# Two difference buffers for the HGRN2 decay levels of a hybrid decoder step, and another order of levels, gates and projections

## The edit

Four things are edited.

1. `D1v` becomes a pair, the second buffer at 2048 of the scratch region `U`, where the transposed queries and keys of group B have been used up. GpSimd's differences of level i wait for the exponentials of level i-2 instead of i-1. `HCD` and `sqo`, two buffers of the tail, move up in `U` to make room.
2. `query_gates` stands ahead of `copy_out` of ticket 15 and of `copy_up_sample` on ScalarE, and `query_bound` ahead of `latent_qk` on VectorE.
3. The levels stand earlier among the tickets on PE, ACT and DVE: the last (level 7) now before ticket 29, where it stood behind ticket 32.
4. The end of group D is cut into `end_decay`, `end_product`, `hgrn`, `turn_sample_gates` (all ahead of tickets 32 and 33) and `turn_end`, `end_keys`, `end_state`, `mix` (behind them).

```diff
-        HCD = cut(U, 2048, 2, 2 * H, HD)
-        sqo = cut(U, 3072, 2, 2 * H, HD)
+        HCD = cut(U, 3072, 2, 2 * H, HD)
+        sqo = cut(U, 4224, 2, 2 * H, HD)
...
-        D1v = cut(actf, 4 * H * NT, H, SEQ)
+        D1v = [cut(actf, 4 * H * NT, H, SEQ), cut(U, 2048, H, SEQ)]
...
-                    if i:
-                        pool.wait_ge(sem("level_exp"), l * len(LEVELS) + i)
+                    if i > 1:
+                        pool.wait_ge(sem("level_exp"), l * len(LEVELS) + (i - 1))
...
+            def end_decay(l):
+
+                act.wait_ge(sem("levels_done"), l + 1)
+                for h in range(H):
+                    last = act.activation(E1v[:, h, :], FD[:, h, 0:SEQ], ACT.Exp, scale=-1.0, bias=FD[:, h, SEQ - 1:SEQ])
+                last.then_inc(sem("end_exp"), 1)
...
+            def end_keys(l):
+
+                act.wait_ge(sem("end_turned"), l * 2 + 2)
+                for i in range(2):
+                    last = act.copy(KE[:, i], bank(2 + i, P, H, DK))
+                last.then_inc(sem("end_copied"), 1)
...
                 softmax_divide(l, 0, K_BMUL)
+                query_bound(l)
                 latent_qk(l)
-                query_bound(l)
+                query_gates(l)
                 latent_qk_rows(l)
-                query_gates(l)
                 level(l, 0)
+                level(l, 1)
+                level(l, 2)
                 softmax_shift(l, 1, A_SCALE, K_AADD)
-                level(l, 1)
+                level(l, 3)
                 softmax_divide(l, 1, None)
                 memory_inputs(l)
-                level(l, 2)
+                level(l, 4)
                 memory_scan(l)
-                level(l, 3)
+                level(l, 5)
+                level(l, 6)
                 memory_weights(l)
-                level(l, 4)
+                level(l, 7)
                 memory_keys(l)
-                level(l, 5)
+                hgrn(l)
                 bound_gates(l, 0)
                 memory_heads(l)
-                level(l, 6)
-                level(l, 7)
+                end_product(l)
                 bound_gates(l, 1)
-                hgrn(l)
+                mix(l)
...
                 turn_qk(l)
+                level(l, 0)
                 project(l, tk(S_MQK, 2), tk(S_MV, 0))
-                level(l, 0)
+                level(l, 1)
                 turn_qk_sample(l)
```

More of the change, by code:

```diff
@@ L829, in level_exp @@
                 if half > 1:
-                    dv, ev = (v.rearrange("p h (n r s) -> p (h n) r s", r=2, s=half) for v in (D1v, E1v))
+                    dv, ev = (v.rearrange("p h (n r s) -> p (h n) r s", r=2, s=half) for v in (D1v[i % 2], E1v))
                     act.activation(ev[:, :, 0, :], dv[:, :, 0, :], ACT.Exp, scale=-1.0)
@@ L833, in level_exp, with copy_sample_gates @@
                 else:
-                    act.activation(E1v, D1v, ACT.Exp)
+                    act.activation(E1v, D1v[i % 2], ACT.Exp)
                     act.drain()
-                    act.activation(D1v, D1v, ACT.Exp, scale=-1.0).then_inc(sem("level_exp"), 1)
+                    act.activation(D1v[i % 2], D1v[i % 2], ACT.Exp, scale=-1.0).then_inc(sem("level_exp"), 1)
+            def end_decay(l):
[3 more added lines that the diff above has]
+                last.then_inc(sem("end_exp"), 1)
+            def copy_sample_gates(l):
+                act.wait_ge(sem("end_turned"), l * 2 + 1)
+                for i in range(3):
+                    last = act.copy(SM[0:DEC, i], bank(4 + i, DEC, H, DK))
+                last.then_inc(sem("end_copied"), 1)
[3 more added lines that the diff above has]
+                    last = act.copy(KE[:, i], bank(2 + i, P, H, DK))
+                last.then_inc(sem("end_copied"), 1)
             def output_gates(l, o):
@@ L884, in _ @@
                 copy_pairs(l, 1, (6, 7))
-                level_exp(l, 3)
+                level_exp(l, 6)
                 copy_out(l, tk(S_DI, 1), tk(S_CO, 0))
                 memory_weights(l)
-                level_exp(l, 4)
+                level_exp(l, 7)
                 copy_out(l, tk(S_CO, 0), tk(S_CO, 2))
-                level_exp(l, 5)
-                copy_out(l, tk(S_CO, 2), tk(S_DG, 0))
+                end_decay(l)
                 output_gates(l, 0)
-                level_exp(l, 6)
-                copy_out(l, tk(S_DG, 0), tk(S_DG, 1))
-                level_exp(l, 7)
+                copy_out(l, tk(S_CO, 2), tk(S_DG, 1))
+                copy_sample_gates(l)
                 copy_out(l, tk(S_DG, 1), tk(S_DG, 2))
+                end_keys(l)
                 output_gates(l, 1)
[L899 to L909, removed]
                 act.wait_ge(sem("row_squares"), l * 4 + 3)
@@ L1349, in hgrn, with mix @@
                 last.then_inc(sem("end_ready"), 1)
+            def mix(l):
                 output_gates(l)
@@ L1842, in hgrn, with turn_end @@
                     for h in range(H):
-                        turn(bank(4 + i, DEC, H, DK)[:, h, :], src[:, h, SEQ:NT], P)
+                        last = turn(bank(4 + i, DEC, H, DK)[:, h, :], src[:, h, SEQ:NT], P)
+                last.then_inc(sem("end_turned"), 1)
+            def turn_end(l):
                 pe.wait_ge(sem("end_ready"), l + 1)
@@ L2025, in _ @@
                 scores(l, 1)
-                project(l, tk(S_MV, 1), tk(S_MV, 3))
-                level(l, 1)
-                project(l, tk(S_MV, 3), tk(S_DI, 0))
+                project(l, tk(S_MV, 1), tk(S_MV, 2))
+                level(l, 2)
+                project(l, tk(S_MV, 2), tk(S_MV, 3))
+                level(l, 3)
+                project(l, tk(S_MV, 3), tk(S_MV, 4))
                 turn_probs(l, 1)
-                level(l, 2)
+                project(l, tk(S_MV, 4), tk(S_DI, 0))
+                level(l, 4)
                 project(l, tk(S_DI, 0), tk(S_DI, 1))
```

44 lines of the change are left out of this document (25 added, 19 removed).

## The computation

```python
y = x + 0.5 * swiglu_1(rmsnorm(x))
(a_cq, a_ckv, a_kr, b_q, b_k, b_v, c_q, c_k, c_v, c_i, c_f, c_o,
 d_q, d_f, d_i, d_g) = split(rmsnorm(y) @ w_in)
# A: latent attention (cached pages for the samples), B: dilated window attention, C: mLSTM
# D: HGRN2, per head (128 keys, 64 values):
lf  = logaddexp(log_sigmoid(d_f), log(lb) + log_sigmoid(-d_f))
kin = (1 - lb) * sigmoid(-d_f);  q = silu(d_q) * 128 ** -0.5
B   = cumsum(lf);  dec[t, s] = exp(B[t] - B[s]) for s <= t
o   = (sum_k q[t,k] * dec[t,s,k] * kin[s,k]) @ d_i
S1  = sum_s kin[s] * exp(B[-1] - B[s]) * d_i[s]
y = y + concat(o_a, o_b, o_c, rmsnorm(o) * silu(d_g)) @ w_out
y = y + 0.5 * swiglu_2(rmsnorm(y))
```

## Baseline

| | |
|---|---|
| median of 3 runs | 1953.93 us (1951.99 to 1957.06) |
| profiled execution, its own time | 1961.99 us |
| its span, first to last instruction | 1960.4 us |
| TensorE busy | 1677.5 us (86%) |
| VectorE busy | 769.1 us (39%) |
| ScalarE busy | 325.7 us (17%) |
| GpSimd busy | 235.5 us (12%) |
| mean granted TensorE clock | 0.913 |
| SwiGLU matmuls, first projection (line 1632) | 636.0 us |

### Profiler output for the unedited kernel

One profiled execution on the slowest core, in us unless ns is written; L12 is line 12 of the kernel. 1 busy time (PEld: TensorE's weight loads), 2 busy tenths in 40 slices (PEclk: granted clock), 3 DMA queues, 4 the chain that ended last, 5 costly groups with the idle time before them and its releaser, 6 DMA issues.

```text
span 1960.4 us, 25417 instructions
## 1 busy us (share of the span) xinstructions
PE 1677.5 (86%) x8942; PEld 1354.5 (69%) x8942; DVE 769.1 (39%) x1403; ACT 325.7 (17%) x854; POOL 235.5 (12%) x307
## 2 busy tenths in 40 slices
PE   4999989976878368999979999899767863799998
PEld 3888867655666157888858888576665651688887
DVE  3444114653456343442124431175434645334411
ACT  1000002421545100000000000033224531000000
POOL 2000001222312310000000000012222322100000
PEclk9999999987789579999989999999777985899999
DMA  6875533320701437786548855232124024568742
GB/s 211 300 255 189 148 107 122 98 66 7 222 2 33 154 110 232 245 291 169 165 154 272 274 161 153 86 126 70 47 93 137 2 87 129 161 203 275 256 129 81
DMA packets 232153, 295.15 MB, mean 151 GB/s; under 512 B 10264, under 2 KB 215240, under 8 KB 228328
## 3 DMA queue, kind: packets, MB, share of 16 engines
q1 hardware_dynamic: 221128, 191.63, 32.2%
q0 software_dynamic: 10912, 102.08, 15.2%
HBM read 287.43 MB, written 73.33 MB: 184 GB/s over the span
## 4 chain that ended last, share of the span: by engine, by line
PE 75%; issue 10%; DVE 5%; POOL 2%; POOLq 2%; DVEq 1%; ACT 1%; DMA 1%; SPq 0%; ACTq 0%
PE bank L1632 32%; PE bank L1649 16%; PE bank L1670 8%; PE bank L1994 3%; PE bank L1676 3%; PE bank L1824 2%; POOLq L604 2%; PE bank L1606 2%; PE bank L1930 2%; DMA h_T<-in_cache_swa_k 1%; PE bank L1666 1%; DVE h_T L1044 1%; PE bank L1949 1%; PE bank L1872 1%; PE bank L1975 1%
## 5 line engine op out<-in xcount | busy, mean ns | idle before, releaser
L1632 PE MATMUL bank<-h_T,ring 128*128 128x264 f32 x2816 | 636.0, 390 | 27.9 <-DVE h_T L1044 27.9
L1632 PEld LDWEIGHTS bank<-h_T,ring 128*128 128x128 f32 x2816 | 540.6, 192 | 123.7 <-issue 29.9
L1649 PE MATMUL bank<-act_T,ring 128*128 128x264 f32 x1408 | 313.9, 386 | 0.0
L1649 PEld LDWEIGHTS bank<-act_T,ring 128*128 128x128 f32 x1408 | 267.5, 190 | 45.8
L1670 PE MATMUL bank<-ring,h_T 128*128 128x256 f32 (+2 forms) x512 | 162.9, 476 | 9.2 <-DVE h_T L1044 9.2
L1051 DVE TENSOR_SCALAR sg<-sg 128x264 f32<-128x264 f32 x88 | 26.2, 298 | 363.8 <-ACT sg L683 363.8
L1053 DVE RECIPROCAL sg<-sg 128x264 f32<-128x264 f32 x88 | 158.6, 1803 | 6.5
L1930 PE MATMUL bank<-wuk,TM 128*128 128x288 f32 x512 | 148.5, 437 | 0.0
L1670 PEld LDWEIGHTS bank<-ring,h_T 128*128 128x128 f32 x512 | 102.2, 204 | 62.1 <-issue 52.6
L1064 DVE SCALAR_TENSOR_TENSOR x_T<-bank,x_T 128x264 f32<-128x264 f32 x48 | 20.7, 432 | 301.3 <-PE bank L1649 259.4
L683 ACT ACTIVATE sg<-bank 128x264 f32<-128x264 f32 x88 | 34.3, 390 | 627.3 <-PE bank L1632 627.3
(11 more groups left out here) (390 smaller groups left out, 1488.9 us busy)
## 6 DMA issues: line engine op xcount, KB each, us to landing
ring<-in_w_gate SPq DMA_DIRECT2D x44, 1024.0 KB, 7.3
ring<-in_w_up SPq DMA_DIRECT2D x44, 1024.0 KB, 9.6
ring<-in_w_down SPq DMA_DIRECT2D x64, 704.0 KB, 6.4
out_s_swa_k<-in_cache_swa_k POOLq DMA_DIRECT2D x16, 2047.0 KB, 10.0
out_s_swa_v<-in_cache_swa_v POOLq DMA_DIRECT2D x16, 2047.0 KB, 15.2
ring<-in_w_in SPq DMA_DIRECT2D x16, 1024.0 KB, 6.3
ring<-in_w_in SPq DMA_DIRECT2D x16, 512.0 KB, 4.4
ring<-in_w_out SPq DMA_DIRECT2D x8, 768.0 KB, 5.5
```

The costliest lines, as they stand in the source:

```text
L1632: last = pe.matmul(bank(2 * q + g, P, NT), w[:, g, c, q * P:(q + 1) * P], h_T[:, c, :], start=(c == 0), stop=(c == KC - 1))
L1649: last = pe.matmul(bank(4 + m % 2, P, NT), w[:, c, :], act_T[:, c, :], start=(c == 0), stop=(c == FT - 1))
```

## Expected

TensorE's waits for the levels' products, paid twice through the clock, were taken to bound the kernel. 24.7 - 5.0 + 8.1 - 2.5 = 25.3 us a layer; 1953.9 - 50 = 1904 us, range 1889 to 1926.

## On the chip

| | before | changed |
|---|---|---|
| median | 1952.96 us (1951.65 to 1957.06) | 1907.01 us (1906.07 to 1908.4) |
| profiled execution, span | 1961.99, 1960.4 us | 1906.47, 1904.9 us |
| mean granted TensorE clock | 0.913 | 0.927 |

A forecast was written before the change was run, and what follows sets the result against it.

The forecast's parts named there:

- The waits between levels go, and everything behind T moves with it: Main forecast: level waits mostly go, all behind the last ticket follows; 20 to 30 us a layer, chance 0.68.
- S to T: From the end of the latent attention scores to the last ticket's end: 72.6 us instead of 97.3, gain 24.7.
- Work: TensorE's work between the latent scores' end and the last ticket's end, after the change: 61.8 us.
- Waits: TensorE's remaining waits in that stretch: 2.0 us before level 3, 0.6 before level 4, 5.0 before level 7.
- Clock: Clock falling behind the wait before level 7: 1.7 us more for the level, 1.5 for the ticket behind it.
- Ahead of S: Before the latent scores' end: 2.4 us wait for keys, level 1's 2.05 and its 0.5 wait; loss 5.0.
- Behind T: From the last ticket's end to the gather of sample 4: 19.8 us instead of 27.9, gain 8.1.
- Contention: VectorE's level products slowed by GpSimd's differences, 1.10 us instead of 0.68: six levels at 0.42, 2.5 us subtracted.
- Second rival: Levels' exponentials wait behind ticket copies on ScalarE; a layer gains only 8 to 20 us, 1914 to 1938; chance 0.19.
- Nothing: Rival: GpSimd's queue and gathers up to the first maximum don't move with the last ticket; 1954 us, chance 0.04.
- Slower: Rival: clock falls at the 2.0 us wait before level 3 and stays at half; 1976 to 1996 us, chance 0.04.

The follow-up runs named there:

- e8: The edits of e1, e3 and e5 together on the changed kernel, leaving the new order of levels among tickets; 1899.39 us, 0.9712.
- e6: Changed kernel with query gate late, level 7's exponentials ahead of ticket 28's copy, level 3's ahead of the scores', level 0's behind ticket 17's copy; 1881.48 us.
- e2: The kernel before with two difference buffers and the buffer moves they need, nothing else of the change; 1954.28 us, 0.9991.
- e5: Changed kernel with tickets 32 and 33 ahead of group D's values and samples' turns again, on TensorE and in ScalarE's copies; 1909.3 us, 0.9754.
- e1: Changed kernel with one difference buffer again, GpSimd's differences of level i waiting for the exponentials of level i-1; 1907.69 us, 0.9748.
- e4: Changed kernel with level 7's exponentials on ScalarE ahead of ticket 28's copy and the memory weights; 1893.39 us, 0.9671.
- e10: The changed kernel again without any edit, as neighbour of e9; 1906.79 us, 0.9745.
- e7: The edits of e6 and e5 together on the changed kernel; 1879.2 us, 0.9603.
- e3: Changed kernel with the query gate and its bound behind the latent norm again, as before; 1898.99 us, 0.9707.
- e9: Changed kernel with nine extra 128x256 matmuls on TensorE in the wait before level 7, results thrown away; 1900.59 us, 0.9712.

## Review

### Why the prediction was right, point by point

- **The waits between levels go, and everything behind T moves with it: shown.** e8, with the order and without the buffer, the early gate and the late tickets, keeps all of the gain. From T to the gather to the first maximum the distances are those forecast: 19.8 and 31.6 us. The drain in front of the maximum held its length.
- **S to T, forecast 72.6, measured 74.1.** Its three terms can be told apart with e6. Work: 61.8 forecast, 60.9. Waits: 7.6 forecast (2.0, 0.6, 5.0), 8.05 (2.18, 0.89, 4.97). Clock: 3.2 forecast, 66.05 - 60.90 = 5.15. The clock was mis-sized, and in place more than in size. At level 7 it cost 1.7 + 0.2, where 1.7 + 1.5 were put. At level 3 nothing was put, because a 2.12 us wait had left it full in the earlier trace rows; it cost 1.4 there (3.45 - 2.05) and 0.2 at the ticket behind. And 1.2 (3.24 - 2.05) and 0.5 (4.12 - 3.62) were lost at level 6 and ticket 28, where TensorE does not wait at all.
- **Ahead of S, forecast a loss of 5.0, measured 8.0 and 6.6.** The 2.4 us wait came out as 2.44, level 1's as 0.66 for 0.5. Left out was the clock: the turn 2.19 for 1.53 and the ticket 8.09 for 7.03, together 1.7. 2.44 + 2.05 + 0.66 + 1.7 = 6.9. In the first layer 1.1 us more lie ahead of the turn (79.6 us from the mixer's start instead of 76.1, of which 2.4 are the wait). They are the mixer's first ticket, 14.03 us instead of 12.97, ahead of everything that was edited; in the second layer it took 14.26 and 14.30, and in the first layer of e2, in the old order, 14.50. So they are no effect of the change, and against e2 the loss is 6.4 and 6.7.
- **Behind T, forecast a gain of 8.1: 8.1 in the first layer, 7.9 in the second.** The number came out, the path only in part, and that is luck. The sum goes from T to the copy of the state, and from its start 11.8 us on to the gather. The copy does start at T + 8.0; the eight turns took 1.09 us at the full clock, not 1.91, and ScalarE's copy of the last ticket, 0.85, was left out. But the copy no longer releases the store. GpSimd issues the seven gathers behind T until 481.24, 9.7 us that the prediction did not price (it looked at their transfers alone), and the store goes out 2.56 us behind the start of the copy instead of 1.10. The 11.8 holds because the stores then follow each other faster, 9.26 us from the state's store to the gather instead of 10.71; why was not found. So it is in both layers of each kernel with the changed tail (2.5 to 2.6, and 9.2 to 9.6), and with e5's tail it is as before (1.10 to 1.12, and 10.8 to 12.0). Nor is the 8.1 all due to the tail's edit: e5 shows that with the tickets first T comes 3.9 us earlier and the gather moves by -1.0 and +1.2. Even so it follows T by 5.2 and 2.9 us less than before. The work moved ahead of T was put at 4.5 in S to T; by e5 it is 3.9, the lower bound, since all of it ran at the full clock there.
- **Contention, 2.5 us subtracted as if all lay on the path: too much.** VectorE's second product took 1.10 to 1.12 us at levels 1, 3 and 4, and 0.68 or 0.69 at levels 2, 5 and 6. 0.42 us each at the three that TensorE waits for is at most 1.3 a layer, and it is already inside their waits. The Trainium skill (GPSIMD Engine Reference, 1 Specifications) has GpSimd and VectorE share the memory interface, with contention where a VectorE instruction has two SBUF inputs. The trace agrees: these three products have GpSimd's differences beside them (403.84 to 407.02 for level 3). Two runs move them. In e1, with one buffer, the differences fall beside levels 2, 5 and 6 too, and the same products take 1.11, 1.09 and 1.09 us; in e6 they end ahead of level 3's (398.91), and it takes 0.68. The surplus covers other misses: at the gather the first layer gains 25.3 + 2.5 - 1.5 (S to T) - 3.0 (ahead of S) = 23.3, which is what the milestones show; the second gains 25.6.
- **The base of the sum was one execution, and a long one.** The milestones of before are those of its profiled execution, 9 us above its median. Against e2, the old order in an execution near its median, the gains at the gather are 21.4 and 24.9 us, together 46.3, where 50.6 were put. From S to T they are 21.0 and 23.9 for 24.7, behind T 6.8 and 7.6 for 8.1, and ahead of S the loss is 6.4 and 6.7 for 5.0. These misses come to 9.3 us in two layers, and the 5.0 subtracted for contention hide about half of them.
- **The second buffer** was costed at nothing, GpSimd being 5 us ahead of use. e1 and e2 show that it is worth nothing, from both sides.
- **Second rival, the waits move instead of going:** one such meeting was foreseen, before level 7. Undone it is worth 14.3 us (e4), and with those at the turn and at level 3 some 25 (e6). So it is true in kind: of the 75 us that e6 gains (1957.0 - 1881.5), the changed kernel has 50 (1956.6 - 1906.8, e10) and leaves 25 in waits of its own making. In size it stayed within the forecast.
- **"Nothing"** is ruled out by the chain, which came forward whole. **"Slower"**: the clock did fall behind the 2.18 us wait, which was its premise, but it came back within the next ticket, and the half clock took 5 us a layer, not 36.

The best kernels of this study are e7 and e6, 1879.2 and 1881.5 us, 4.0 and 3.8% below before and 1.4 and 1.3% below the changed kernel.

### What to carry to other kernels

In a queue written out by hand, look at what stands between a copy that waits for another engine and the work that the other engine waits for next; moving two exponentials ahead of one copy gave 14 us here, and the engine had been idle where they went. Price a wait of TensorE with the clock behind it, and a moved buffer or tail by doing it alone: here the buffer and the late tickets are worth nothing, the early gate loses, and the order of the levels gives all. When work is moved ahead of a milestone, follow the milestone behind it (here the gather), since the first one only shows the shift. And where a stretch comes out at the forecast length, look whether it is still released by the same thing.

### What was not expected of the hardware

- The same wait does not always have the same price, not even in one kernel. Level 3 stands behind a wait of 2.18 to 2.21 us in both layers of the changed kernel, e1, e3, e4, e5, e8, e9 and e10. In 15 of these 16 places it took 2.91 to 3.66 us, in the first layer of e8 2.05, and the second layer of e8 has the same instructions ahead of it and the same 2.21 us wait. Behind the 2.12 us of the earlier trace rows, at another place of the order, the level took 2.05 in both layers of the kernel before and of e2. So neither the wait alone nor the instructions ahead decide it. What does was not settled.
- The clock also falls while TensorE is busy: at level 6 and ticket 28, behind a ticket of the samples (128x64, 64 matmuls) and turns of four rows. The changed kernel has 3.24 and 4.12 us there instead of 2.05 and 3.62, with no wait. In the ten kernels with the new order level 6 waits for 0.38 us at most and took 2.78 to 3.61 us in 19 of 20 places; only in the first layer of e6 it took 2.05. A shorter wait at level 3 is not the reason: it is 1.10 us in both layers of e6 and e7, and three of these four places lose the clock at level 6 (2.98 us in e6, 2.89 and 2.98 in e7).
- Filling a wait with work that is thrown away made the kernel 6.2 us faster, of which 3.6 are shown to be the clock at level 7 and the ticket behind it.
- GpSimd's issues of gathers are not of one length. In the changed kernel the last two ahead of the state's store took 1.52 and 1.35 us, the others about 1, and the store went out 2.1 us behind the end of the copy of the state (479.10). The gather behind it was not later for that, since the stores then took less time.

```profile
476.64 1.12 POOL L445 DMA_INDIRECT ring<-in_cache_mla_krope,pidx  x1 [0.30 <-issue]
478.06 1.52 POOL L445 DMA_INDIRECT ring<-in_cache_mla_krope,pidx  x1 [0.31 <-issue]
479.89 1.35 POOL L445 DMA_INDIRECT ring<-in_cache_mla_krope,pidx  x1 [0.30 <-issue]
481.24 0.84 POOL L576 DMA_DIRECT2D out_p_hgrn_S<-ring  x1
```
